# Sparse-attention scores as three fp32r products over a joint key layout, and the compressed values' sum as one stacked product

## What was changed

Scores become three fp32r products of split queries and split keys. The keys are laid out jointly: `keysA` holds, for each group, the first 128 selected keys, the first 128 window keys and the compressed keys (272 columns); `keysB` holds the later 128 of both kinds (256 columns). Query tile 0 uses `keysA` alone; tile 1 uses `keysA` into one PSUM bank (`S`) and `keysB` into the next (`T`), and `Sc` is gone. The second filler chunk of a group is cut in two halves, and two heads' scores go before each half. ScalarE makes the high parts of keys and queries, VectorE the low parts. One of the four split slots is lent to the keys from the first key-value chunk until the last scores; the rest of that stretch runs with three. The high parts of the queries have one buffer where queries had two. The product of compressed probabilities and values, before one float32 matmul over 15 rows, becomes one fp32r matmul over 96 rows that hold high and low parts stacked; VectorE writes the stack in `weigh`, and ScalarE and VectorE split the compressed values. The splitting of the embedding operand for the second block moves behind the attention.

```diff
+    def half(self, name, i, part):
+
+        b = self.blocks[name]
+        key = b["chunks"][i][0]
+        n = len(b["chunks"])
+        if part == 0:
+            self.chunk_no[key] = len(self.chunks)
+            self.chunks.append(b["chunks"][i])
+            first = name not in self.block_no
+            if first:
+                self.block_no[name] = len(self.block_no)
+            self.sched.append(("chunk", name, i, first, False, 0))
+        else:
+            self.uses += 1
+            self.used_up[self.chunk_no[key]] = self.uses
+            self.sched.append(("chunk", name, i, False, i == n - 1, 1))
+        self.opened = 1 - part
+        self.upto[name] = len(self.chunks)
+        self.done_at[name] = self.uses
...
+    def slots(self, lent_from, lent_to):
+
+        self.slot, self.slot_before = [], []
+        last_in = [None] * SPLIT_SLOTS
+        for c in range(len(self.chunks)):
+            n = SPLIT_SLOTS - 1 if lent_from <= c < lent_to else SPLIT_SLOTS
+            i = min(range(n), key=lambda j: -1 if last_in[j] is None else last_in[j])
+            self.slot.append(i)
+            self.slot_before.append(last_in[i])
+            last_in[i] = c
...
+        self.upto[name] = len(self.chunks) - self.opened
...
-        m("Sc", g)
-        for hd in range(HPG):
-            m("S", g, 1, hd)
-        r(fill[1][0], [fill[1][1]])
+        for part in range(2):
+            for hd in range(2 * part, 2 * part + 2):
+                m("S", g, 1, hd)
+                m("T", g, 1, hd)
+            plan.half(fill[1][0], fill[1][1], part)
...
-    o += [("norm", "nsa", j) for j in range(4)] + [("p", 2)]
+    o += [("norm", "nsa", j) for j in range(4)]
     for g in range(NG):
         o += [("PV", g, 0), ("PV", g, 1)]
+    o += [("p", 2)]
...
+    plan.slots(plan.chunk_no[("kc", 0)], plan.upto[("T", NG - 1, 1, HPG - 1)] + AHEAD)
...
+        keysA = [[(whi[SPLIT_SLOTS - 1][:, (4 * lo + g) * KEYS_A:(4 * lo + g + 1) * KEYS_A] if 4 * lo + g < 7
+                   else keysA_last[:]) for g in range(NG)] for lo in range(2)]
+        keysB = [[wlo[SPLIT_SLOTS - 1][:, (4 * lo + g) * 2 * P:(4 * lo + g + 1) * 2 * P] for g in range(NG)]
+                 for lo in range(2)]
+        q_hi, q_lo = xhi["B"][:, HPG:2 * HPG], xlo["B"][:, HPG:2 * HPG]
+        PTc = phi[:].rearrange("p a t -> p (a t)")
+        vcmp = plo[:].rearrange("p a t -> p (a t)")
...
-                    if c >= SPLIT_SLOTS:
-
-                        act.wait_ge(chunk_used, plan.used_up[c - SPLIT_SLOTS])
-                    nc.scalar.activation(whi[c % SPLIT_SLOTS][:, 0:size], raw[c % RAW_SLOTS][:, 0:size],
+                    if plan.slot_before[c] is not None:
+
+                        act.wait_ge(chunk_used, plan.used_up[plan.slot_before[c]])
+                    nc.scalar.activation(whi[plan.slot[c]][:, 0:size], raw[c % RAW_SLOTS][:, 0:size],
...
                 def queries(g):
-                    copy_block(f"nsa_q{g}", [qTg[g % 2][:, 2 * b:2 * b + 2] for b in range(2)], q_on)
+                    name = f"nsa_q{g}"
+                    before_block(name)
+                    for b in range(2):
+                        ins = nc.scalar.activation(q_hi[:, 2 * b:2 * b + 2],
+                                                   pair(name)[b][:].rearrange("p (a t) -> p a t", a=2), ACT.Copy)
+                    q_on(ins)
+
+                def keys(name, at_):
+
+                    before_block(name)
+                    for b in range(2):
+                        src = pair(name)[b][:].rearrange("p (a t) -> p a t", a=2)
+                        for a in range(2):
+                            nc.scalar.activation(keysA[0][2 * b + a][:, at_:at_ + P], src[:, a, 0:P], ACT.Copy)
+                            ins = nc.scalar.activation(keysB[0][2 * b + a][:, at_:at_ + P], src[:, a, P:T], ACT.Copy)
+                    key_on(ins)
 
                 squares(4, 1)
...
-                freed[("vcmp",)] = cmp_on(nc.scalar.activation(vcmp[0:NCMP], bank("vcmp")[0:NCMP, :], ACT.Copy))
+                nc.scalar.activation(vcmp[0:64], bank("vcmp")[0:64, :], ACT.Copy)
+                signal(vcmp_hi_ready)(nc.scalar.activation(PTc[64:96], bank("vcmp")[64:96, :], ACT.Copy))
...
-                    act.wait_ge(scores_done, g * 2 * each + (each + HPG + 2 * hd + 2 if qt else 3 * hd + 3))
+                    act.wait_ge(scores_done, g * 2 * each + each * qt + 3 * hd + 3)
...
-                        n = NCMP if kind == "c" else P
-                        freed[("PT", g, qt, kind)] = pt_on(nc.scalar.activation(
-                            PT[0:n, KINDS[kind]], bank("PT", g, qt, kind)[0:n, :], ACT.Copy))
+                        if kind == "c":
+                            ins = nc.scalar.activation(PTc[0:96], bank("PT", g, qt, kind)[0:96, :], ACT.Copy)
+                        else:
+                            ins = nc.scalar.activation(PT[:, KINDS[kind]], bank("PT", g, qt, kind), ACT.Copy)
+                        freed[("PT", g, qt, kind)] = pt_on(ins)
...
                         queries(g + 1)
                     split_until(plan.upto[("PV", g, 1)] + AHEAD)
                     y_hi_g(g, 1)
+                p_hi(2)
...
+                def keys_lo(name, at_, n):
+
+                    dve.wait_ge(keys_hi_ready, n)
+                    for b in range(2):
+                        src = pair(name)[b][:].rearrange("p (a t) -> p a t", a=2)
+                        for a in range(2):
+                            g = 2 * b + a
+                            nc.vector.tensor_tensor(keysA[1][g][:, at_:at_ + P], src[:, a, 0:P],
+                                                    keysA[0][g][:, at_:at_ + P].bitcast(F32), ALU.subtract)
+                            ins = nc.vector.tensor_tensor(keysB[1][g][:, at_:at_ + P], src[:, a, P:T],
+                                                          keysB[0][g][:, at_:at_ + P].bitcast(F32), ALU.subtract)
+                    freed[name] = key_lo_on(ins)
...
+                def queries_lo(g):
+
+                    name = f"nsa_q{g}"
+                    dve.wait_ge(queries_hi_ready, g + 1)
+                    for b in range(2):
+                        ins = nc.vector.tensor_tensor(q_lo[:, 2 * b:2 * b + 2],
+                                                      pair(name)[b][:].rearrange("p (a t) -> p a t", a=2),
+                                                      q_hi[:, 2 * b:2 * b + 2].bitcast(F32), ALU.subtract)
+                    freed[name] = q_lo_on(ins)
...
                 cmp_lo(1)
                 for j in range(4):
                     if j == 2:
 
                         split_until(plan.upto["cmp_v"] + AHEAD)
                     norm_lo_pair("kv", "nsa", "C", j)
-                p_lo(2)
-
+                    if j == 1:
+                        keys_lo("kw", P, 2)
+                keys_lo_cmp()
+
+                split_until(plan.upto["nsa_q0"] + AHEAD)
+                queries_lo(0)
+                dve.wait_ge(vcmp_hi_ready, 1)
+                freed[("vcmp",)] = signal(compressed_ready)(nc.vector.tensor_tensor(
+                    vcmp[64:96], bank("vcmp")[64:96, :], PTc[64:96].bitcast(F32), ALU.subtract))
...
-                    def compressed(src, hh):
-                        return sc_on(nc.vector.tensor_tensor_reduce(
-                            out=probc[qt][:, hh, 0:NCMP], in0=src, in1=cv["cmp_mask"][:, qt * NCMP:(qt + 1) * NCMP],
-                            scale=-NSA_SCALE, scalar=3e38, op0=ALU.add, op1=ALU.min,
-                            accum_out=nmax[qt][:, 3 * hh:3 * hh + 1]))
-
-                    if qt:
-                        before_misc("Sc", g)
-                        for hd in range(HPG):
-                            freed[("Sc", g)] = compressed(bank("Sc", g)[:, hd * NCMP:hd * NCMP + NCMP], hd)
+                    mask = cv["causal"][:, T - K:T].rearrange("p (b k) -> p b k", k=P)
                     for hd in range(HPG):
-                        before_misc("S", g, qt, hd)
-                        ps = bank("S", g, qt, hd)
+                        if qt:
+                            before_misc("S", g, qt, hd)
+                            before_misc("T", g, qt, hd)
+                            ps = two_banks("S", g, qt, hd)
+                        else:
+                            before_misc("S", g, qt, hd)
+                            ps = bank("S", g, qt, hd).unsqueeze(1)
                         for a in range(2):
                             j = 3 * hd + 1 + a
-                            reached = sc_on(nc.vector.tensor_tensor_reduce(
-                                out=prob[qt][:, hd, a, 0:K], in0=ps[:, a * K:a * K + K], in1=mask,
+                            sc_on(nc.vector.tensor_tensor_reduce(
+                                out=prob[qt][:, hd, a, 0:K].rearrange("p (b k) -> p b k", k=P),
+                                in0=ps[:, :, a * P:a * P + P], in1=mask,
                                 scale=-NSA_SCALE, scalar=3e38, op0=ALU.add, op1=ALU.min,
```

(154 more changed lines are left out.)

20 lines of the change are left out of this document (8 added, 12 removed).

## The program it belongs to

```python
s_c = einsum('bgrqd,bgnd->bgrqn', q, k_cmp) * scale      # 15 compressed keys
o_c = einsum('bgrqn,bgnd->bgrqd', masked_softmax(s_c), v_cmp)
s_s = einsum('bgrqd,bgqnkd->bgrqnk', q, ks) * scale      # selected keys
o_s = einsum('bgrqnk,bgqnkd->bgrqd', masked_softmax(s_s), vs)
s_w = einsum('bgrqd,bgkd->bgrqk', q, kw) * scale         # window keys
o_w = einsum('bgrqk,bgkd->bgrqd', softmax(s_w), vw)
return gates[..., 0:1] * o_c + gates[..., 1:2] * o_s + gates[..., 2:3] * o_w
```

## Where the time went without the edit

| what | before |
|---|---|
| time, median of 3 runs | 916.99 us (916.43 to 917.31) |
| the profiled execution's own time | 917.05 us |
| its span | 915.0 us |
| TensorE (PE) busy | 888.4 us, 97% |
| VectorE (DVE) busy | 569.2 us, 62% |
| ScalarE (ACT) busy | 482.7 us, 53% |
| PE's share of the chain that ended last | 90% |
| granted TensorE clock, mean | 0.994 of full speed |

### Profiler output for the unedited kernel

One profiled execution on the slowest core, in us unless ns is written; L12 is line 12 of the kernel. 1 busy time (PEld: TensorE's weight loads), 2 busy tenths in 40 slices (PEclk: granted clock), 3 DMA queues, 4 the chain that ended last, 5 costly groups with the idle time before them and its releaser, 6 DMA issues.

```text
span 915.0 us, 13668 instructions
## 1 busy us (share of the span) xinstructions
PE 888.4 (97%) x5662; PEld 786.1 (86%) x5662; DVE 569.2 (62%) x831; ACT 482.7 (53%) x709; POOL 37.1 (4%) x48
## 2 busy tenths in 40 slices
PE   5999999999999999999999999899999999999995
PEld 5998898888799988878878687788998889999994
DVE  4885565546685675544646346786559548567675
ACT  5433433327655766665757436644434448756630
POOL 1000000000100000000000002100020000000002
PEclk9999999999999999999999999999999999999998
DMA  8755544543767875324142356465556526454421
GB/s 296 269 191 182 183 134 144 196 140 113 231 200 251 278 233 165 126 93 127 58 138 75 131 185 208 158 237 184 190 177 232 184 92 212 157 185 152 132 86 46
DMA packets 81325, 154.95 MB, mean 169 GB/s; under 512 B 3761, under 2 KB 11953, under 8 KB 81265
## 3 DMA queue, kind: packets, MB, share of 16 engines
q1 hardware_dynamic: 79760, 149.23, 48.9%
q0 software_dynamic: 1504, 4.85, 1.8%
HBM read 153.03 MB, written 1.05 MB: 168 GB/s over the span
## 4 chain that ended last, share of the span: by engine, by line
PE 90%; ACT 3%; DVE 3%; DMA 2%; issue 1%; POOL 0%; SPq 0%; POOLq 0%; DVEq 0%; ACTq 0%
PE acc L1742 14%; PE acc L1743 13%; PE acc L1744 13%; PE acc L1733 7%; PE acc L1734 7%; PE acc L1735 7%; PE acc L1720 5%; PE acc L1718 5%; PE acc L1719 5%; PE misc L1873 2%; DMA raw<-in_ret_w_in_dram 2%; PE misc L1761 2%; PE misc L1846 2%; ACT whi L773 2%; DVE wlo L1168 1%; PE misc L1862 1%
## 5 line engine op out<-in xcount | busy, mean ns | idle before, releaser
L1168 DVE TENSOR_TENSOR wlo<-raw,whi 128x2048 fp32r<-128x2048 f32 (+1 forms) x145 | 317.4, 2204 | 166.8 <-ACT whi L773 166.2
L773 ACT ACTIVATE whi<-raw 128x2048 fp32r<-128x2048 f32 (+1 forms) x145 | 266.6, 1845 | 162.1 <-PE acc L1735 81.1
L1742 PE MATMUL acc<-xhiA,whi 128*128 128x256 f32 x576 | 165.2, 287 | 0.5 <-DVE wlo L1168 0.5
L1743 PE MATMUL acc<-xloA,whi 128*128 128x256 f32 x576 | 163.6, 284 | 0.0
L1744 PE MATMUL acc<-xhiA,wlo 128*128 128x256 f32 x576 | 163.4, 284 | 0.0
L1742 PEld LDWEIGHTS acc<-xhiA,whi 128*128 128x128 f32 x576 | 110.9, 193 | 2.9 <-issue 2.2
L1743 PEld LDWEIGHTS acc<-xloA,whi 128*128 128x128 f32 x576 | 110.9, 193 | 0.0
L1744 PEld LDWEIGHTS acc<-xhiA,wlo 128*128 128x128 f32 x576 | 110.9, 193 | 0.0
L1742 PE MATMUL acc<-xhiC,whi 128*128 128x256 f32 x320 | 93.6, 292 | 0.3 <-DVE xloC L1192 0.3
L1744 PE MATMUL acc<-xhiC,wlo 128*128 128x256 f32 x320 | 90.7, 283 | 0.0
L1743 PE MATMUL acc<-xloC,whi 128*128 128x256 f32 x320 | 90.7, 283 | 0.0
(11 more groups left out here) (253 smaller groups left out, 1579.6 us busy)
## 6 DMA issues: line engine op xcount, KB each, us to landing
raw<-in_w_in_dram SPq DMA_DIRECT2D x36, 1024.0 KB, 5.1
raw<-in_ret_w_in_dram SPq DMA_DIRECT2D x22, 1024.0 KB, 5.2
raw<-in_nsa_w_in_dram SPq DMA_DIRECT2D x16, 1024.0 KB, 5.2
raw<-in_kv_w_dram SPq DMA_DIRECT2D x12, 1024.0 KB, 5.3
raw<-in_ret_w_out_dram SPq DMA_DIRECT2D x8, 1024.0 KB, 5.1
raw<-in_ple_w_gate_dram SPq DMA_DIRECT2D x8, 1024.0 KB, 5.2
raw<-in_nsa_w_out_dram SPq DMA_DIRECT2D x8, 1024.0 KB, 5.1
raw<-in_cmp_w_k_dram SPq DMA_DIRECT2D x4, 1024.0 KB, 7.2
```

The costliest lines, as they stand in the source:

```text
L773: nc.scalar.activation(whi[c % SPLIT_SLOTS][:, 0:size], raw[c % RAW_SLOTS][:, 0:size], ACT.Copy).then_inc(hi_done, 1)
L1168: nc.vector.tensor_tensor(wlo[c % SPLIT_SLOTS][:, 0:size], raw[c % RAW_SLOTS][:, 0:size], whi[c % SPLIT_SLOTS][:, 0:size].bitcast(F32), AL ...
L1742: nc.tensor.matmul(o, wh, xh, start=s0, stop=False, skip_group_check=True)
L1743: nc.tensor.matmul(o, wh, xl, start=False, stop=False, skip_group_check=True)
```

## Timing with the edit

Slower: a run takes 3.7% more time than it did.

| | before | after |
|---|---|---|
| time, median of 4 runs | 916.71 us (916.12 to 917.31) | 950.92 us (947.44 to 952.21) |
| ratio to before | | 1.0367, 95% interval 1.0338 to 1.0396 |
| span of the profiled execution | 915.0 us | 949.6 us |
| TensorE busy | 888.4 us, 97% | 886.2 us, 93% |
| mean granted TensorE clock | 0.994 | 0.978 |

A forecast was written before the change was run, and what follows sets the result against it. TensorE was taken to bound the stretch from 340 to 530 us. The sum was 917 - 20 + 8 + 6 + 2 = 913 us if every wait counts in full, with 909 us likeliest, range 899 to 918.

The forecast's parts named there:

- 20 us of gain: TensorE, scores and compressed values' product: float32 work replaced by fp32r matmuls removes about 20 us, five per group.
- 8 + 6 us of waits in the groups: Inside groups: 2 us per group behind VectorE's filler split, 8 in all; 2 us three times for the next queries.
- 2 us ahead of them: First queries, key splits and a slot less in the compression: together perhaps 2 us.
- The last 4 us, down to 909: Whole sum, from 913 to 909 us: one wait shortens the next, since late engines catch up meanwhile.
- What bounds the stretch: Between 340 and 530 us: TensorE, busy for all but 0.3 us at the full clock.
- The wait for the queries' low part: Ahead of the next queries: with three slots, nearly 6 us of splitting against 3.7 us of cover; 2 us, three times.
- the third head's bank and the first transposes: Tile 1 of a group: banks wait for VectorE's split and one head's scoring, transposes for small copies; 2 us per group.
- The strongest way to the other side: In the groups: each split waits in turn with three slots, TensorE stands 6 us per group, near 921 us; slower 0.19.

## Review

### Why the prediction was wrong

The prediction was 909 us (899 to 918), faster; the change is slower, 950.92 against 916.71 us.

**The main cause.** The change lends one of four split slots to the keys, from the first key-value chunk to the last scores. Weight chunks are split three ahead, in ScalarE's and VectorE's own program order, and with three slots the chunk three ahead needs the slot of the chunk that TensorE is using. So every step that stands behind such a split waits for TensorE to end its chunk, and then TensorE waits for that step. With one slot fewer and nothing else of the change, the kernel before took 936.01 us, 19 us more. With the whole change and four slots it took 923.31 us, 27.6 us less than with three. (For room, that kernel kept one group's first keys for all scores, and split the others narrower.)

**Where the sum went wrong.** The prediction's sum was 917 - 20 us of gain + 8 + 6 us of waits in the groups + 2 us ahead of them = 913 us. So it had the groups 6 us shorter and the stretch before them 2 us longer. Measured, the groups took 14.0 us more and the stretch 21.3 us more: each was off by about 20 us. The last 4 us, down to 909, were taken off because one wait would shorten the next. The trace shows no sign of it: the waits of 1.97, 1.73 and 0.82 us recur in group after group at their full size.

**The first failed step: the stretch before the scores was priced at "perhaps 2 us" and cost 21.3 us.** The first scores moved from 353.09 to 374.40 us. Two things meet there. The slot: one fewer delays the first scores of the kernel before by 6.5 us. And the place of one step: the low part of the selected keys stands in VectorE's program behind the compression block and two splits, which themselves waited for weights to arrive, though TensorE needs the PSUM tiles that it frees directly after its block. That wait was 8.8 us, and the slow clock directly behind it cost some 1.9 us more (19 matmuls in 4.2 us, 2.3 at the full clock). With four slots the wait was still 8.55 us, so the slot did not make it. With that step moved ahead and nothing else, the first scores came 11.5 us earlier and the time fell by as much, to 939.47 us; 3.2 of the 11.5 us are clock that the changed kernel lost behind two later waits. The prediction's text follows no engine's program through this stretch; it does so only inside the groups, where the arithmetic of the change is.

**What bounds the stretch: right.** TensorE does, and that is why every wait of it showed in full.

**The gain: mis-sized.** It was put at 20 us, five per group. The trace gives 3.8 per group, 15 in all: at the full clock (with four slots) the first tile's scores took 1.51 us as split products in place of 2.64 us, the second tile's 3.08 us, without a wait of 0.43 us between its halves, in place of 3.93 us, and the compressed values' product saved 0.91 us twice. A group's period says much the same: 41.25 us before, and 38.87 us with four slots, of which 1.54 us are waits. The error was to add the busy times of lines that alternate, with too small an allowance for their overlap (32 us for scores that took 26 us by their starts); a matmul's record runs on after the next has started, so two alternating lines count the same time twice. Starts are the measure.

**The second failed step, the waits inside a group: the mechanism right, the price too low.** The wait for the queries' low part was forecast at 2 us, three times, and measured 1.97 us, three times. For the third head's bank and the first transposes 2 us were forecast, and 0.82 and 0.61 us measured. Not forecast was the same kind of split standing ahead of VectorE's gating, which delayed the fourth transposes of the second tile by 1.73 us. Nor was the clock: from a group's first scores to its second tile TensorE took 8.84 us with three slots and 7.27 us with four, for the same matmuls. So the second group took 44.86 us in place of 41.25, and of the 3.8 us gained nothing was left. The first group lost most, 48.24 us in place of 41.27: its third and fourth heads waited 0.47 and 1.59 us for PSUM banks, and to its second tile it took 12.2 us, at a mean granted clock of 0.72. With splits two ahead in place of three the second group took 38.86 us, with three slots all the same, and with four slots 38.87 us: the groups lose by the look-ahead that no longer fits the slots, not by the slots themselves. But two ahead delayed the first scores by another 5.6 us, to 379.96 us, so 940.28 us in all: in the projections and the compression the chunks are needed.

That these steps wait although their inputs are there is a matter of order in one engine: VectorE took up the queries' low part at 421.25 us, when its split had ended, while ScalarE had delivered at 419.99 us. The Trainium skill ("TensorE: Matmul & The Clock Gate", "Architectural detail: the array is 16x 32x32, not 1x 128x128") calls ScalarE and VectorE strict first-in, first-out. The trace agrees: the step started 1.26 us after its input was there.

**The strongest way to the other side** was named rightly, splits waiting in turn with three slots, but priced at 921 us, for the groups alone. More than half of the loss lay ahead of the groups.

**What is left of the forecast.** With four slots and the one step moved, in a kernel that keeps one group's first keys for all scores, the time was 914.13 us, 0.9966 of before (0.9951 to 0.9981). Later groups keep 2.4 of their 3.8 us (38.87 us in place of 41.25), with three waits of 0.4 to 0.6 us each in the rest. The first group loses instead: its scores start at 355.68 us, 2.6 us later than before, and the next group's follow after 43.22 us in place of 41.27, behind waits for PSUM banks and a slow chunk. How much of the loss before the scores each single split behind the lent slot makes was not taken apart, and a kernel that has four slots and all its keys was not run.

### What to carry to other kernels

Where a change borrows a buffer from a pipeline, check the look-ahead against what is left: with n slots, a split n chunks ahead waits for the chunk in use, and every step behind it in that engine's program inherits the wait. Follow each engine's program, in order, through the whole time for which the buffer is lent, and not only where the new arithmetic is; a step that frees an accumulator must stand ahead of waits that the accumulator's next user does not need. Take the gain of interleaved matmuls from their starts in the timeline, since busy times by line count overlapping records twice.

### What the runs showed of the hardware that was not expected

Waits of under 2 us stood ahead of a fall of the clock. After waits of 1.73, 0.49 and 1.97 us within 15 us (from 407.7 to 422.6 us), the chunk behind the scores ran at a mean granted clock of 0.82, so partly at 1.2 and partly at 2.4 GHz, and 48 matmuls took 6.9 us in place of 5.8. In the kernel with four slots the waits of 0.43, 0.62 and 0.49 us in a group left the filler chunks at 5.8 us each. But the length of a wait alone does not settle it. The same wait of 1.85 us stands in the changed kernel and in the one with the selected keys' low part made early, and the stretch behind it had a granted clock of 0.69 in the first and 1.00 in the second; why is open. By stretch, in the changed kernel:

```profile
324.43:330.00 5.57, 5.57 (x17) 4.42 (x18) 4.35 (x2) 0.15 (x1) 0.00 (x0) 0.69 0.77 247
```

and in the other:

```profile
316.12:322.00 5.88, 5.88 (x28) 4.91 (x28) 4.35 (x2) 0.19 (x2) 0.00 (x0) 1.00 0.80 259
```

The new fp32r products of 272 columns started 0.13 us apart at the full clock, in proportion to the 0.12 us of 256 columns.
